# Recurrence stage: PSUM in tiles of two banks, evictions over 1024 elements, units dealt out anew

## The diff under test

PSUM is allocated as four tiles of two banks. A gate step covers a whole segment: two matmuls into one tile for each of the two gates, each followed by one tanh over 1024 elements; the two tiles are used again by the next segment. A unit is now a pair of banks for cv, zx, zy and for the merge gates, whose gf and gr of one token tile form one unit "g" with one tanh and one store of 512 KB; "x1" is a single zx bank. Unit u waits for the eviction of unit u-2. The three staging tiles for gates have 1024 elements where six had 512. The units are dealt anew: the matmuls of 128x512 in them go from 72, 72, 72, 72 in the four windows of a head to 72, 80, 72, 64, each with 8 gate matmuls, and with md in the third.

```diff
-    ps = [nc.alloc_psum_tensor(f"ps{i}", [128, 512], F32) for i in range(8)]
+    ps2 = [nc.alloc_psum_tensor(f"ps{i}", [128, 2, 512], F32) for i in range(4)]
+    ps = [ps2[i // 2][:, i % 2, :] for i in range(8)]
...
-    GR = [al(f"GR{i}", [128, 512], F32) for i in range(4)]
-    GR += [Alloc(g_off + 2048 * i)(f"GR{4 + i}", [128, 512], F32) for i in range(2)]
+    GR = [al(f"GR{i}", [128, 2, 512], F32) for i in range(2)]
+    GR += [Alloc(g_off)("GR2", [128, 2, 512], F32)]
...
-    BESIDE = ("cv cv gf gr gf gr cv cv gf gr gf", "zx gf zx gr zx gr zx gf gr", "md zx gr zx zx zx zy zy zy zy", "cv cv gf gr gf cv cv zy zy zy zy")
-    LAST_BESIDE = ("cv cv gf gr gf gr cv cv gf gr gf gr", "gf gr gf gr gf gr gf gr", "md zy zy zy zy", "zy zy zy zy")
-    SPLIT = (3, 5)
+    BESIDE = ("cv g cv g g x1", "zx g zx g g", "md zx g x1 zy zy", "cv g cv zy zy")
+    LAST_BESIDE = ("cv g cv g g", "g g g g g", "md zy zy", "zy zy")
+    SPLIT = 2
+    KEEP = (1, 1, 2, 1)
     unit_no, unit_evicted, unit_list = {}, [], {}
+    tiles = {}
...
-        def beside(kind, head, k, u):
-            if u >= 4:
-                q.wait_ge(*unit_evicted[u - 4])
-            bank = ps[4 + u % 4]
+        def beside(kind, head, k, width, u):
+            if u >= 2:
+                q.wait_ge(*unit_evicted[u - 2])
+            banks = ps2[2 + u % 2]
             if kind == "cv":
                 q.wait_ge("l_dg", head + 1)
                 if head > 0:
                     evicted(q, "zx", head, 7)
-                c0 = cv_tile(head, k) * TW
-                for tap in range(4):
-                    ins = e.matmul(bank[:], lhsT=LDG[:, head % 2, tap, :], rhs=ZXH[:, c0 + tap:c0 + tap + TW], start=tap == 0, stop=tap == 3)
+                for i in range(2):
+                    c0 = cv_tile(head, k + i) * TW
+                    for tap in range(4):
+                        ins = e.matmul(banks[:, i, :], lhsT=LDG[:, head % 2, tap, :], rhs=ZXH[:, c0 + tap:c0 + tap + TW],
+                                       start=tap == 0, stop=tap == 3)
                 ins.then_inc(*inc("l_unit"))
...
-            if kind == "zx":
+            if kind == "g":
+                q.wait_ge(f"wlf{head % 2}", 16 * (head // 2 + 1))
+                q.wait_ge(f"wlr{head % 2}", 16 * (head // 2 + 1))
+                work = [(WLF[head % 2], k), (WLR[head % 2], k)]
+            elif kind == "zx":
                 q.wait_ge("wlx", 16 * head)
-                w, tile = WLX, k
-            elif kind == "zy":
+                work = [(WLX, k + i) for i in range(width)]
+            else:
                 q.wait_ge("wly", 16 * (head + 1))
-                w, tile = WLY, zy_tile(head, k)
-            elif kind == "gf":
-                q.wait_ge(f"wlf{head % 2}", 16 * (head // 2 + 1))
-                w, tile = WLF[head % 2], k
-            else:
-                q.wait_ge(f"wlr{head % 2}", 16 * (head // 2 + 1))
-                w, tile = WLR[head % 2], k
-            for kc in range(8):
-                ins = e.matmul(bank[:], lhsT=w[:, kc, :], rhs=HB[tile][:, kc, :], start=kc == 0, stop=kc == 7)
+                work = [(WLY, zy_tile(head, k + i)) for i in range(width)]
+            for i, (w, tile) in enumerate(work):
...
-        def gate_step(n):
-            h, di, d, oi, hf = segment(n // 2)
+        def gate_step(g):
+            h, di, d, oi, hf = segment(g)
             gs = slice((d * 8 + h) * 128, (d * 8 + h + 1) * 128)
-            c0 = hf * TH + (n % 2) * TW
             q.wait_ge("l_ub", 4 * h + conv_order(h).index(hf) + 1)
-            b = 2 * (n % 2)
-            q.wait_ge("l_tanh", 2 * (n - 2) + 1)
-            e.matmul(ps[b][:], lhsT=GA[:, gs], rhs=LUB[:, c0:c0 + TW], start=True, stop=True).then_inc(*inc("l_gmm"))
-            q.wait_ge("l_tanh", 2 * (n - 2) + 2)
-            e.matmul(ps[b + 1][:], lhsT=GX[:, gs], rhs=LUB[:, c0:c0 + TW], start=True, stop=True).then_inc(*inc("l_gmm"))
+            for x, weights in enumerate((GA, GX)):
+                q.wait_ge("l_tanh", 2 * (g - 1) + x + 1)
+                for i in range(2):
+                    c0 = hf * TH + i * TW
+                    ins = e.matmul(ps2[x][:, i, :], lhsT=weights[:, gs], rhs=LUB[:, c0:c0 + TW], start=True, stop=True)
+                ins.then_inc(*inc("l_gmm"))
...
-            gate_step(4 * w)
-            gate_step(4 * w + 1)
-            for unit in units[:SPLIT[0]]:
+            gate_step(2 * w)
+            for unit in units[:SPLIT]:
                 beside(*unit)
-            gate_step(4 * w + 2)
-            for unit in units[SPLIT[0]:SPLIT[1]]:
+            gate_step(2 * w + 1)
+            for unit in units[SPLIT:]:
                 beside(*unit)
-            gate_step(4 * w + 3)
-            for unit in units[SPLIT[1]:]:
-                beside(*unit)
...
-        def tanh_step(n):
-            g = n // 2
+        def tanh_step(g):
             h, di, d, oi, hf = segment(g)
             r_, i_, a_ = LSET[g % 3]
-            b = 2 * (n % 2)
-            ts_ = slice((n % 2) * TW, (n % 2 + 1) * TW)
             q.wait_ge("l_h", g - 2)
             if g == 2:
                 q.wait_ge("y_st", 64)
-            q.wait_ge("l_gmm", 2 * n + 1)
-            e.activation(out=r_[:, ts_], in_=ps[b][:], func=AF.Tanh, bias=gab[:, d, h:h + 1], scale=0.5).then_inc(*inc("l_tanh"))
-            q.wait_ge("l_gmm", 2 * n + 2)
-            e.activation(out=i_[:, ts_], in_=ps[b + 1][:], func=AF.Tanh, bias=gxb[:, d, h:h + 1], scale=0.5).then_inc(*inc("l_tanh"))
+            for x, (dst, bias) in enumerate(((r_, gab), (i_, gxb))):
+                q.wait_ge("l_gmm", 2 * g + x + 1)
+                e.activation(out=dst[:].rearrange("p (i c) -> p i c", i=2), in_=ps2[x][:], func=AF.Tanh, bias=bias[:, d, h:h + 1],
+                             scale=0.5).then_inc(*inc("l_tanh"))
...
-        def gate(kind, head, k, u):
-            n = gate_no[kind, head, k]
+        def gate(head, k, u):
+            n = gate_no[head, k]
             q.wait_ge("l_unit", u + 1)
-            q.wait_ge(f"gst{n % 6}", 16 * (n // 6))
-            e.activation(out=GR[n % 6][:], in_=ps[4 + u % 4][:], func=AF.Tanh, scale=0.5).then_inc(*inc("l_eva"))
+            q.wait_ge(f"gst{n % 3}", 16 * (n // 3))
+            e.activation(out=GR[n % 3][:], in_=ps2[2 + u % 2][:], func=AF.Tanh, scale=0.5).then_inc(*inc("l_eva"))
 
         def gelu(head, k, u):
             q.wait_ge("l_unit", u + 1)
             for i in range(4):
                 q.wait_ge(f"rst{i}", 16 * head)
             c0 = zy_tile(head, k) * TW
-            e.activation(out=GTL[:, c0:c0 + TW], in_=ps[4 + u % 4][:], func=AF.Gelu_apprx_tanh).then_inc(*inc("l_eva"))
+            e.activation(out=GTL[:, c0:c0 + TH].rearrange("p (i c) -> p i c", i=2), in_=ps2[2 + u % 2][:],
+                         func=AF.Gelu_apprx_tanh).then_inc(*inc("l_eva"))
...
-                e.tensor_copy(out=ZXH[:, 2 + k * TW:2 + (k + 1) * TW], in_=ps[4 + u % 4][:]).then_inc(*inc("l_evd"))
+                e.tensor_copy(out=ZXH[:, 2 + k * TW:2 + (k + width) * TW].rearrange("p (i c) -> p i c", i=width),
+                              in_=ps2[2 + u % 2][:, 0:width, :]).then_inc(*inc("l_evd"))
                 return
             ti = cv_tile(head, k)
             if head > 0:
                 q.wait_ge("l_bu", 8 * (head - 1) + 4 + k // 2 + 1)
                 q.wait_ge("l_ub", 4 * head)
-            e.tensor_scalar(out=LU[:, ti * TW:(ti + 1) * TW], in0=ps[4 + u % 4][:], scalar1=lcb[:, head:head + 1], scalar2=None,
-                            op0=ALU.add).then_inc(*inc("l_evd"))
+            e.tensor_scalar(out=LU[:, ti * TW:(ti + 2) * TW].rearrange("p (i c) -> p i c", i=2), in0=ps2[2 + u % 2][:],
+                            scalar1=lcb[:, head:head + 1], scalar2=None, op0=ALU.add).then_inc(*inc("l_evd"))
...
-            for unit in units[:2]:
+            for unit in units[:KEEP[w % 4]]:
...
-                    e.dma_start(out=gate_s[k, head][:, 0 if kind == "gf" else 1, :], in_=GR[n % 6][:]).then_inc(*inc(f"gst{n % 6}", 16))
+                    e.dma_start(out=gate_s[k, head], in_=GR[n % 3][:]).then_inc(*inc(f"gst{n % 3}", 16))
```

More of the change, by code:

```diff
@@ L721, in build_program @@
     RG = [Alloc(DYN + 16384 + 4096 * i)(f"rgn{i}", [128, 2048], BF16) for i in range(4)]
-    need("y_st row_st l_gc gst0 gst1 gst2 gst3 gst4 gst5 rst0 rst1 rst2 rst3 "
+    need("y_st row_st l_gc gst0 gst1 gst2 rst0 rst1 rst2 rst3 "
          "l_dg l_unit l_eva l_evd l_ub l_gmm l_tanh l_exp l_aa l_aa2 l_sq l_b l_bu l_h l_car l_hs l_ro")
@@ L752, in plan @@
         out = []
-        for kind in kinds.split():
+        for token in kinds.split():
+            kind = "zx" if token == "x1" else token
             head = h + 1 if kind == "zx" or (kind == "cv" and p == 3) else h
@@ L756, in plan @@
                 continue
-            k = head if kind == "md" else len([1 for key in unit_no if key[0] == kind and key[1] == head])
-            unit_no[kind, head, k] = len(unit_evicted)
+            if kind == "md":
+                k, width = head, 1
```

(74 more changed lines are left out.)

## The program it belongs to

```python
h_lat = modulate(x, norm1_g[l], sh1, sc1)
z_f, z_x, z_y, z_g = split_in(h_lat @ w_in[l])     # 512, 1024, 1024, 2 x 1024 columns

def lru_coeffs(u, ga_w, ga_b, gx_w, gx_b, lam):    # per head of 128 channels, per direction
    r = sigmoid(einsum("bnhi,hij->bnhj", uh, ga_w) + ga_b)
    i = sigmoid(einsum("bnhi,hij->bnhj", uh, gx_w) + gx_b)
    log_a = -LRU_C * r * softplus(-lam)
    a = exp(log_a)
    mult = sqrt(max(-expm1(2.0 * log_a), 1e-12))
    return a, mult * (i * u)

u = dwconv1d(z_x, conv_w, conv_b)                  # 4 taps
h_f = linear_scan(a_f, b_f, h0[0])
h_b = flip(linear_scan(flip(a_b), flip(b_b), h0[1]))
r = ((h_f + h_b) * gelu(z_y)) @ w_r
g_f, g_r = split(sigmoid(z_g))
x = x + g1 * ((g_f * f + g_r * r) @ w_o)           # f: the Fourier mixer; then the ConvFFN
```

## The kernel as it stood

| | before |
|---|---|
| median of 3 runs | 2523.28 us |
| lowest, highest | 2514.34, 2841.24 us |
| profiled execution: time, span | 2512.63 us, 2511.1 us |
| PE (TensorE matmul) busy | 2214.5 us, 88% |
| DVE (VectorE) busy | 1747.7 us, 70% |
| ACT (ScalarE) busy | 1251.2 us, 50% |
| POOL (GpSimd) busy | 581.3 us, 23% |
| gate_s<-GR transfers | 128 of 256.0 KB, 8.2 us to landing |

### Profiler output for the unedited kernel

How to read it: one execution, slowest core, us unless ns; L and a number is a source line. 1 busy time by engine, 2 the same in 40 slices (tenths; PEclk the granted TensorE clock), 3 DMA queues, 4 the chain that set the end, 5 groups by cost and what they waited for, 6 DMA issues and landing times.

```text
span 2511.1 us, 36328 instructions; the slowest of 8 cores (2487.5 to 2511.1 us)
## 1 busy us (share of the span) xinstructions
PE 2214.5 (88%) x11288; PEld 1086.3 (43%) x11288; DVE 1747.7 (70%) x2069; ACT 1251.2 (50%) x2143; POOL 581.3 (23%) x960
## 2 busy tenths in 40 slices
PE   1685689888999974999989999998999899999996
PEld 1442434433434431455544555554444455555443
DVE  2675658887888875777759888882347988886234
ACT  2564778887888882344454444432113344443101
POOL 1000022211221100232341223324131223333222
PEclk9897799999999997999999999999999999999998
DMA  9636299999877476999864444446884444444784
GB/s 173 168 126 179 93 181 155 163 156 156 179 152 180 153 121 207 286 277 274 267 174 120 115 113 123 128 131 180 308 288 128 113 113 124 126 132 113 252 287 142
DMA packets 301163, 430.23 MB, mean 171 GB/s; under 512 B 82048, under 2 KB 208896, under 8 KB 300720
## 3 DMA queue, kind: packets, MB, share of 16 engines
q1 hardware_dynamic: 195504, 309.41, 41.1%
q0 software_dynamic: 105472, 118.50, 25.7%
HBM read 317.34 MB, written 131.18 MB: 179 GB/s over the span
## 4 chain that ended last, share of the span: by engine, by line
PE 52%; issue 2%; DVE 2%; DMA 2%; SPq 1%; ACT 1%; POOL 0%; DVEq 0%; ACTq 0%; POOLq 0%
PE ps L1580 23%; PE ps L1638 11%; PE ps L1610 7%; PE ps L1271 4%; PE ps L1262 4%; PE ps L1255 2%; SPq L1526 1%; PE ps L1281 1%; DMA rgn<-wd_s 0%; DVE ACG L1804 0%; DMA GG<-gate_s 0%; POOL out L1928 0%; DMA RB<-r_s 0%; DMA XR<-x_s 0%; DVE DT L1861 0%
## 5 line engine op out<-in xcount | busy, mean ns | idle before, releaser
L1580 PE MATMUL ps<-H,rgn 128*128 128x512 bf16 (+1 forms) x3520 | 634.2, 342 | 1.6 <-ACT U L1699 0.9
L1580 PEld LDWEIGHTS ps<-H,rgn 128*128 128x128 bf16 x3520 | 300.0, 98 | 340.5 <-issue 3.9
L1913 POOL DMA_DIRECT2D PB<-P x480 | 253.7, 605 | 582.4 <-DVE P L1833 494.3
L1804 DVE SCALAR_TENSOR_TENSOR ACG<-DU,TAP,ACG 128x1008 f32<-128x1008 bf16 (+1 forms) x224 | 281.1, 1255 | 1.7
L1804 DVE SCALAR_TENSOR_TENSOR ACV<-DU,TAP,ACV 128x1008 f32<-128x1008 bf16 (+1 forms) x224 | 281.0, 1255 | 0.8
L1699 ACT ACTIVATE U<-ps 128x512 bf16<-128x512 f32 x240 | 142.1, 600 | 276.3 <-PE ps L1580 241.8
L1610 PE MATMUL ps<-UT,DG 128*128 128x512 bf16 x960 | 226.4, 394 | 19.1 <-DMA UT<-U 11.4
L1833 DVE SCALAR_TENSOR_TENSOR P<-ps,FBQ,GTG 128x512 bf16<-128x512 f32 x120 | 89.7, 748 | 145.6 <-ACT GTG L1743 97.8
L1610 PEld LDWEIGHTS ps<-UT,DG 128*128 128x128 bf16 x960 | 136.3, 146 | 97.1 <-issue 28.5
L1724 ACT ACTIVATE DU<-ps 128x512 bf16<-128x512 f32 x112 | 82.7, 742 | 153.6 <-PE ps L1580 153.5
L1752 ACT ACTIVATE JUNKN<-XR 128x1024 bf16<-128x1024 f32 x32 | 33.5, 1047 | 237.9 <-DVE XR L1864 237.9
(11 more groups left out here) (188 smaller groups left out, 3624.6 us busy)
## 6 DMA issues: line engine op xcount, KB each, us to landing
UT<-U SPq DMA_DIRECT2D x480, 70.1 KB, 2.3
gate_s<-GR SPq DMA_DIRECT2D x128, 256.0 KB, 8.2
GG<-gate_s SPq DMA_DIRECT2D x64, 512.0 KB, 6.0
DG<-dg_s SPq DMA_DIRECT2D x60, 512.0 KB, 4.6
rgn<-wu_s SPq DMA_DIRECT2D x44, 512.0 KB, 5.7
rgn<-wd_s SPq DMA_DIRECT2D x40, 512.0 KB, 6.1
wdh<-wd_s SPq DMA_DIRECT2D x40, 512.0 KB, 6.0
XA<-x SPq DMA_DIRECT2D x8, 2048.0 KB, 10.0
```

The source lines that it names most:

```text
L1580: ins = e.matmul(o, lhsT=panel[:, kc, wi * 128:wi * 128 + 128], rhs=rhs, start=kc == 0, stop=kc == 7)
L1804: ins = e.scalar_tensor_tensor(out=a, in0=src[:, r0 + lo:r0 + hi, c0 + dc:c1 + dc], scalar=w, in1=a, op0=ALU.mult, op1=ALU.add)
L1913: e.dma_start(out=PB[32 * g:32 * g + 32, p_chunk(k), 512 * p:512 * p + 512], in_=P[p_buffer(k)][p:128:4, g, :]).then_inc(*inc("p_dmax" if ...
```

## Measured

New time over old: 1.0107, so slower.

| | before | after |
|---|---|---|
| median of 6 runs | 2522.94 us | 2549.01 us |
| ratio after/before, 95% interval | | 1.0107 [1.0079, 1.0136] |
| profiled execution: time, span | 2512.63, 2511.1 us | 2543.97, 2542.4 us |
| the stage: first gate matmul to VectorE's first MG of the next stage, mean of the cores | 660.0 us | 688.5 us |
| ACT busy, DVE busy over the span | 1251.2, 1747.7 us | 1226.1, 1735.7 us |

The kernel got slower by 1%, some 26 us, although ScalarE and VectorE have less to do. Some executions of every kernel take up to 14% longer, with a lower granted clock on one die or both; the ratios here leave them out. In the mean of the cores the profiled span grew by 29.6 us, and 28.5 of them lie between the first gate matmul and the start of the next stage, so nearly all of the loss is in the recurrence.

What follows compares the result with a forecast made beforehand. The prediction took TensorE and ScalarE, both nearly full in a head, to bound the kernel. 2523 - 12 = 2511 us, and with a little for the stage's tail 2508 us; range 2484 to 2532 us.

Steps and rivals of the forecast that it cites:

- The bound: Where the change acts, TensorE and ScalarE are nearly full: busy 72.9 and 69.5 us of about 80 per head.
- What the pairing saves: Per head, paired tanhs, gates and gelus save ScalarE 4.4 us; paired evictions save VectorE perhaps 1.5 us.
- What of it reaches the end: Of the savings in each head, 1.5 us is kept in the kernel's time, 12 us in all.
- The thinner cover: A bank frees only with its whole pair, so TensorE covers a late eviction with 3.2 us of matmuls, not 4.8.
- the strongest way to the other side: VectorE evicts only behind a drive and a scan; cover fails by 1 us in three windows of four; about 2535 us.
- The single transfer per gate pair: One transfer for each gate pair: counted as saving nothing.

## Afterwards

### Why the prediction was wrong

I predicted 2508 us in a range of 2484 to 2532 us; the median is 2549.01 us, 1.07% above the kernel before. The main cause: the paired tiles and the new dealing turned TensorE's four waits of 1.28 to 1.81 us per head into one of 1.44 and two of over 2 us, and behind the long ones the granted clock fell to half for a few microseconds. On one core TensorE's idle time in a steady head is 7.5 us before and 7.8 to 8.3 us after, while its busy time for the same matmuls rose from 70.9 to between 72.9 and 74.2 us, and the head from 78.3 to between 81.2 and 82.05 us. With the two long waits filled with useless matmuls the clock stayed at 1.00 and the head fell to 79.5 us, so the half clock costs 1.7 to 2.5 of the 2.9 to 3.7 us. The other 1.2 us went when VectorE also evicted the pairs ahead of its scan: 78.3 us. With VectorE's new order alone two heads of one core had the same three waits, of 2.31, 2.13 and 1.53 us, and took 78.34 us at a clock of 1.00 and 80.87 at 0.96. In the whole stage the filler took back 15.5 of the 28.5 us, in one profiled execution of each kernel.

The second cause: two early heads of each core, the second and third of the seven periods from one modulation unit to the next, grew by 11.6 us together. That comes with the new dealing, as the table below shows.

Point by point:

- **The bound.** I said that TensorE and ScalarE are both nearly full. This held, and VectorE belonged in the sentence: in the fourth and first windows of a head it runs without a gap, one segment every 9.33 us. I also said that TensorE's 7 idle us per head go largely to waits for ScalarE's tanh and gelu. In a steady head these are about half, 3.6 of 7.4 us; the longest wait, 1.81 us, was for VectorE, and 1.53 us were for a gate eviction.
- **What the pairing saves.** I estimated 4.4 us of ScalarE per head; it is 3.1 to 3.2 (67.8 to 64.6 us busy). For VectorE I estimated 1.5 us; it is 1.6 (65.0 to 63.4). The durations of single instructions promise more than that, since instructions that follow each other overlap: two gate tanhs in a row took 1.09 us, not 2 x 0.592, and the four tanhs of a segment 2.43 us from the first start to the last end, where the two of 1024 elements take 2.12. By its own duration a biased tanh over 1024 elements takes 1109 ns against 2 x 696, a gate eviction 1016 against 2 x 592. On the first of these the Trainium skill, "ScalarE: Activation LUTs", section "What ACT_TABLE_LOAD costs", gives about 280 ns plus 0.833 ns per element for an activation with a pointer bias. That makes an estimated 706 and 1133 ns, and the trace agrees within 3%.
- **What of it reaches the end: the step that failed.** I counted 1.5 us per head kept, 12 us in all. None was, and a steady head lost 2.9 to 3.7 us. ScalarE's idle time in front of its gate evictions rose, for 400 to 1000 us, from 53.0 to 108.7 us. Shortening ScalarE's list removed waits that came from its length (gelu: 12.5 to 3.9 us), while the wait for one answer grew with the size of the answer: the tanh that TensorE waits for in the third window takes 1.1 us instead of 0.7, and stands behind an eviction of 1.0 instead of 0.6 us. The wait went from 1.28 to 2.13 us; with either of the two alone, the longer tanh or the longer eviction, it was 1.71 us.
- **The thinner cover.** I named it, and as the strongest way to the other side I put failing evictions at 1 us in three windows of four, 2535 us. The mechanism was right, and the waits came near that size: TensorE waits 1.44 and 2.04 to 2.17 us per head for the convolution's eviction, where it did not wait before. What I counted for them was too small, since I left out the clock behind them. VectorE comes round every 9.33 us, and the new dealing brings the second convolution 6.05 us after the first where it came 9.5 us after. With single banks the same dealing gave waits of 1.0 us and less and steady heads of 77.9 to 79.0 us on most cores, so it takes both.
- **What I left out: the clock.** I priced every wait at its own length. The trace of the kernel before already held the warning: its clock was 1.00 through the steady heads and 0.94 in the one head with a wait of 6.8 us. A wait is priced right only with what the clock does behind it, here another 1.7 us behind a wait of 2.1. The Trainium skill, "TensorE: Matmul & The Clock Gate", section "A second HAM failure mode: psum-queue depth-cycling", describes a TensorE that micro-idles between groups of matmuls while it cycles through PSUM banks, and so oscillates between the two levels. The traces agree: the changed kernel's heads show a granted clock of 0.96 to 0.98 where the kernel before shows 1.00.
- **The parts.** By the slowest core each part moved the kernel little: the dealing alone made it 1.0024 times as long, the paired gate products alone 1.0014 (with an interval that includes 1), and the change without the paired gate products 1.0045; all together 1.0107. The slowest core hides a part of it. In the executions compared, the mean over the cores is 15.2 us longer with the dealing alone (2521.1 against 2505.9 us), 6.5 us with the paired gate products alone, and 18.6 us with the change without them. The stage in the mean of the cores, and in it the two early heads together and the other five, in one profiled execution each:

| kernel | stage, us | two early heads | other five |
|---|---|---|---|
| before | 660.0 | 164.1 | 392.3 |
| the whole change | 688.5 | 175.7 | 407.1 |
| only the new dealing | 677.7 | 178.1 | 393.3 |
| only the paired gate products | 672.3 | 166.7 | 400.9 |
| the change without the paired gate products | 682.1 | 171.3 | 404.3 |
| the change, evictions ahead of the scan | 679.7 | 173.0 | 400.0 |
| the change, long waits filled | 673.1 | 169.8 | 396.2 |
| the change, with both | 667.3 | 168.3 | 392.0 |

The dealing alone loses 14.0 us in the two early heads and 1.1 in the other five; the paired gate products alone lose 2.5 and 8.6. What in the dealing makes the early heads longer stays open.
- **The single transfer per gate pair.** I counted nothing. In the two early heads, while GpSimd's queue moves w_up in pieces of 704 KB, TensorE waits 3.8 and 8.2 us on the slowest core for gate evictions that wait for a store; before it was one wait of 6.8 us for a tanh, behind such an eviction. In the mean of the cores the two heads concerned take 85.2 + 90.6 us against 78.6 + 85.5, which is 4.8 us more than twice the 3.4 us of a steady head. The dealing alone, with single stores, had heads of 86.3 and 91.9 us there, so they are as long without the larger store; the store was not tried by itself.

The sum, in the mean of the eight cores: 3.0 us in the first period, 6.5 + 5.0 us in the two early ones, 10.1 us in the next three and 1.7 us in the last, then 0.7 us ahead of the first head's modulation unit and 1.5 us at the end of the stage: 28.5 us, as much as the stage grew.

### What to carry to other kernels

Before two PSUM banks are joined into one tile, look at who waits for the eviction: a larger tile makes the instruction cheaper and its answer later, and the bank stays taken until the whole tile is out. Count a wait of TensorE together with the granted clock behind it: in the kernel before, four waits of 1.28 to 1.81 us per head cost their length alone, and behind one of 2.1 us there were 1.7 us more. The length of the longest wait did not decide it; with the new dealing alone one of 1.28 us with three of 0.20 right behind it was at times enough. When an engine in the loop comes round at a fixed interval, look at the interval at which its units are dealt: VectorE came round every 9.33 us, and with single banks the convolution had no wait for it at 9.5 us from the last one and waits of up to 1.0 us at 6.05, with pairs of banks 2.1 us at 6.05. Compare the mean over the cores with the slowest core; they can disagree on what a part costs. And where a long wait can't be removed, matmuls that nothing uses can be cheaper than idling.

### What the runs showed of the hardware

- Useless matmuls made a kernel faster: 16 per head, 3.0 us of busy time, shortened a head from between 81.2 and 82.05 to 79.5 us, by keeping the granted clock at 1.00.
- The fall of the clock does not follow from one wait's length alone. With VectorE's evictions ahead of its scan, the same wait of 2.31 us was followed by full clock on one core and by half clock on another. With the new dealing alone, four waits of 1.28, 0.20, 0.20 and 0.20 us within 2 us were followed by half clock in one head and by full clock in the next. With the gate products paired alone, heads of 79.2 and 80.9 us came in about equal number. Heads without any half clock had waits of up to 2.83 us in that kernel; the kernel before never lost it in steady heads, with waits of up to 1.81 us.
- A head's length is the same to a few hundredths of a microsecond on all eight cores once the clock is held: 79.50 to 79.52 us with the filler, 78.32 to 78.35 us with the filler and the early evictions.
- Instructions of ScalarE that follow each other overlap: four tanhs over 512 elements of PSUM, 0.69 us each, took 2.43 us from the first start to the last end.
